# Two-layer diffusion transformer: from the mixer's output product to the router's logits in one stage, conditioning products on four column groups

## What was changed

The four blocks between the mixer and the routing become one, `mix_end`, which goes tile by tile and also makes the logits of each tile; the product's columns now come as both halves of one tile in turn. The rows of `v` are stored and the router's tables loaded there. The mixer's output is placed at the other end of SBUF. Each conditioning product now spreads its eight matmuls over four groups of 32 output partitions (`silu_c` is padded with zeros to 32 columns); ScalarE copies the 128 partitions out, and one more matmul with `group_rows` adds the four groups into two rows. Two conditioning products run in layer 0's `mix_end` and three in its routing, in place of two in the residual, two in the norm and one in the routing. The constants are loaded ahead of the first weights.

```diff
@@ Modulation @@
+    GROUPS = 4
     def product(self, pe, i):
+
         w = self.net.stream.take(pe, self.at[i])
+        if i and len(self.banks) == 1:
+            self.add_groups(pe, i - 1)
         if i >= len(self.banks):
             pe.wait_ge(self.s_raw, self.first + i - len(self.banks) + 1)
+        bank = self.banks[i % len(self.banks)]
         for c in range(KC):
-            mm = pe.matmul(self.net.ps[0:2, self.banks[i % len(self.banks)], :], self.net.silu_c[:, :, c], w[:, c, :], start=(c == 0), stop=(c == KC - 1))
+            g = c % self.GROUPS
+            mm = pe.matmul(self.net.ps[g * 32:(g + 1) * 32, bank, :], self.net.silu_c[:, :, c], w[:, c, :], start=(c < self.GROUPS), stop=(c >= KC - self.GROUPS))
         mm.then_inc(self.s_mm, 1)
+        if i and len(self.banks) > 1:
+            self.add_groups(pe, i - 1)
+        if i == self.count - 1:
+            self.add_groups(pe, i)
+
+    def add_groups(self, pe, i):
+        n = self.first + i
+        pe.wait_ge(self.s_part, n + 1)
+        pe.matmul(self.net.ps[0:2, self.banks[i % len(self.banks)], :], self.net.k("group_rows"), self.parts[:], start=True, stop=True).then_inc(self.s_sum, 1)
 
     def copy_out(self, act, i):
         n = self.first + i
+        if i:
+            self.row_out(act, i - 1)
         act.wait_ge(self.s_mm, n + 1)
+        act.activation(self.parts[:], self.net.ps[:, self.banks[i % len(self.banks)], :], ACT.Copy).then_inc(self.s_part, 1)
+        if i == self.count - 1:
+            self.row_out(act, i)
+
+    def row_out(self, act, i):
+        n = self.first + i
+        act.wait_ge(self.s_sum, n + 1)
         if n >= self.SLOTS:
             act.wait_ge(self.s_out[n % self.SLOTS], 16 * (n // self.SLOTS))
         act.activation(self.rows[:, n % self.SLOTS, :], self.net.ps[0:2, self.banks[i % len(self.banks)], :], ACT.Copy).then_inc(self.s_raw, 1)
...
@@ first_rows @@
+                    sp.dma_start(self.const[:], a["const"][:, 0:self.early]).then_inc(s_const, 16)
                     self.stream.load(sp, rows.end, 1)
...
-                    act.activation(self.silu_c[:], cT[:], ACT.Silu).then_inc(s_silu, 1)
+                    act.wait_ge(s_zero, 1)
+                    act.activation(self.silu_c[:, 0:2, :], cT[:], ACT.Silu).then_inc(s_silu, 1)
...
+                    pool.memset(self.silu_c[:], 0.0).then_inc(s_zero, 1)
...
@@ new @@
+    def plan_out(self, layer, n):
+        self.s_out = self.sem(None, "mixer_output")
+        return [self.stream.enter(self.a["mix_w_out"][layer][:, h * 512:(h + 1) * 512], KC, 512, self.s_out, 2 * (n - 1) + h + 1)
+                for h in range(2)]
+    def mix_end(self, layer, mixed, w_at, v, vT, router, tables, rows=None):
+        nc, a, ps = self.nc, self.a, self.ps
+        n = vT.shape[2] // P
+        groups = range(n // NL)
+        TB, WB, LB = 0, 2, 6
+        rw, rb = router
+        s_out = self.s_out
+        with ExitStack() as st:
+            oT = self.sb(st, "mixed_T", [P, KC, n * P])
+            g = self.sb(st, "gains", [P, 2, D])
+            gate = self.sb(st, "gate", [P, 2, D])
+            scale = self.sb(st, "scale", [P, 2, D])
+            shift = self.sb(st, "shift", [P, 2, D])
...
+            def row(group, part):
+                return bcast_rows(self.ada_dram[layer, group, part * D:(part + 1) * D], P)
+            with nc.Block() as block:
+                @block.sync
+                def _(sp):
+                    sp.dma_start(g[:, 0, :], bcast_rows(a["norm_mix_post"][layer], P)).then_inc(s_gate, 16)
+                    self.rows_stored(sp, layer, False, (2,))
+                    for i in groups:
+                        sp.dma_start(gate[:, i, :], row(i, 2)).then_inc(s_gate, 16)
+                    self.behind = w_at[-1] + 1
+                    self.stream.load(sp, self.behind, 1 if rows else 0)
+                    sp.dma_start(g[:, 1, :], bcast_rows(a["norm_ffn_pre"][layer], P)).then_inc(s_mod, 16)
+                    self.rows_stored(sp, layer, True, (0, 1))
+                    for i in groups:
+                        sp.dma_start(scale[:, i, :], row(i, 4)).then_inc(s_mod, 16)
+                        sp.dma_start(shift[:, i, :], row(i, 3)).then_inc(s_mod, 16)
+                    for to, of in tables:
+                        sp.dma_start(to, of).then_inc(s_rt, 16)
+                    sp.dma_start(rw[:], a["router_w"][layer].rearrange("(p c) e -> p c e", c=KC)).then_inc(s_rt, 16)
+                    sp.dma_start(rb[:], bcast_rows(a["router_b"][layer], P)).then_inc(s_rt, 16)
+                    if rows:
+                        rows.load_bias(sp)
+                    def store_v(i):
+                        sp.wait_ge(s_u, i + 1)
+                        sp.dma_start(self.v_dram[i * P:(i + 1) * P, :], v[:, i, :]).then_inc(s_v, 16)
+                    for i in range(n - 2):
+                        store_v(i)
+                    if rows:
+                        self.behind = rows.end
+                    self.stream.load(sp, self.behind, 1 if rows else 0)
+                    for i in range(n - 2, n):
+                        store_v(i)
+                    if rows:
+                        rows.store(sp)
+                    sp.wait_ge(s_rt, 64)
+                    sp.wait_ge(s_v, 16 * n)
+                if rows:
+                    @block.gpsimd
+                    def _(pool):
+                        rows.add_bias(pool)
+                @block.tensor
+                def _(pe):
+                    def turn(at, x):
+                        if at:
+                            pe.wait_ge(s_td, at)
+                            pe.wait_ge(s_ta, at)
+                        for c in range(KC):
+                            tr = pe.transpose(ps[:, TB + c // 4, (c % 4) * P:(c % 4 + 1) * P], x[:, c, :], self.k("ident"))
+                        tr.then_inc(s_t, 1)
+                    def product(i, half):
+                        if i >= 2:
+                            pe.wait_ge(s_taken, i - 1)
+                        pe.wait_ge(s_td, i + 1)
+                        pe.wait_ge(s_ta, i + 1)
+                        for c in range(KC):
+                            mm = pe.matmul(ps[:, WB + 2 * (i % 2) + half, :], oT[:, c, i * P:(i + 1) * P], w[half][:, c, :], start=(c == 0), stop=(c == KC - 1))
+                        mm.then_inc(s_out, 1)
+                    def turn_mixed(i):
+                        turn(i, mixed[:, i, :].rearrange("p (q c) -> p c q", c=KC))
+                    def turn_v(i):
+                        pe.wait_ge(s_u, i + 1)
+                        turn(n + i, v[:, i, :].rearrange("p (q c) -> p c q", c=KC))
+                    def logits(i):
+                        pe.wait_ge(s_td, n + i + 1)
+                        pe.wait_ge(s_ta, n + i + 1)
+                        for c in range(KC):
+                            mm = pe.matmul(ps[0:NE, LB, i * P:(i + 1) * P], rw[:, c, :], vT[:, c, i * P:(i + 1) * P], start=(c == 0), stop=(c == KC - 1))
+                    turn_mixed(0)
+                    turn_mixed(1)
+                    w = [self.stream.take(pe, at) for at in w_at]
+                    for i in range(n):
+                        for half in range(2):
+                            product(i, half)
+                            if 2 * i + half + 2 < n:
+                                turn_mixed(2 * i + half + 2)
+                        if i == 0:
+                            pe.wait_ge(s_rt, 64)
+                            if rows:
+                                rows.product(pe, 0)
+                        if i:
+                            if i > 1:
+                                logits(i - 2)
+                            turn_v(i - 1)
+                    logits(n - 2)
+                    if rows:
+                        for i in range(1, rows.count):
+                            rows.product(pe, i)
+                    turn_v(n - 1)
+                    logits(n - 1)
+                @block.scalar
+                def _(act):
+                    act.preload_act_table_set("natural_log_exp_and_others")
+                    chain = Chain(act, s_a)
+                    def turned(at, dst):
+                        act.wait_ge(s_t, at + 1)
+                        act.activation(dst, ps[:, TB + 1, :].rearrange("p (c t) -> p c t", c=4), ACT.Copy).then_inc(s_ta, 1)
+                    for i in range(n):
+                        turned(i, oT[:, 4:8, i * P:(i + 1) * P])
+                    for i in range(n):
+                        for half in range(2):
+                            act.wait_ge(s_out, 2 * i + half + 1)
+                            chain(act.activation(junk[:, half * 512:(half + 1) * 512], ps[:, WB + 2 * (i % 2) + half, :], ACT.Square, accum_out=ss[:, i, half:half + 1]))
+                        chain(act.activation(ss[:, i, 1:2], ss[:, i, 1:2], ACT.Identity, scale=1.0 / D, bias=self.k("eps")))
```

(152 more changed lines are left out.)

15 lines of the change are left out of this document (6 added, 9 removed).

## What the kernel has to compute

```python
for i in range(DEPTH):                 # DEPTH = 2, D = 1024, 256 latent and 256 context tokens, float32
    # six conditioning rows for each of latents (c) and context (c_ctx)
    shift1, scale1, gate1, shift2, scale2, gate2 = jnp.split((silu_c @ ada_w[i] + ada_b[i])[:, None, :], 6, axis=-1)
    u = rms_norm(h, norm_mix_pre[i]) * (1 + scale1) + shift1
    ...                                # layer 0: attn_mixer; layer 1: rec_mixer; both end with concatenate([...]) @ w_out
    h = h + gate1 * rms_norm(o, norm_mix_post[i])          # o is the mixer's output
    v = rms_norm(h, norm_ffn_pre[i]) * (1 + scale2) + shift2
    # moe_ffn: 64 experts, top 8
    scores = jax.nn.sigmoid((t @ router_w).astype(jnp.float32))
    ...
    h = h + gate2 * rms_norm(f, norm_ffn_post[i])
```

## Where the time went without the edit

| | |
|---|---|
| median of 3 runs | 2398.61 us (2394.76 to 2408.58) |
| the profiled execution | 2394.87 us, span 2393.0 us, mean granted clock 0.885 |
| PE busy | 1896.2 us (79%) |
| DVE busy | 794.0 us (33%) |
| ACT busy | 413.1 us (17%) |
| POOL busy | 246.7 us (10%) |
| L255 PE, the conditioning products | 384 matmuls, 181.1 us busy |
| L602 PE, dense products, the mixer's output among them | 448 matmuls, 158.6 us busy |
| `ring<-in_ada_w` | 24 loads of 2048 KB, median 10.1 us from issue to landing |

### Profiler output for the unedited kernel

The page is one execution under the profiler, slowest core; times in us unless marked ns, Lnnn a source line. Parts: engine busy times, 40 slices in busy tenths (PEclk is TensorE's granted clock), DMA queues, the critical chain, the costliest instruction groups (busy, mean ns, idle before and its releaser), DMA issues. The chain is left out here.

```text
span 2393.0 us, 24239 instructions
## 1 busy us (share of the span) xinstructions
PE 1896.2 (79%) x7064; PEld 883.1 (37%) x7064; DVE 794.0 (33%) x2489; ACT 413.1 (17%) x903; POOL 246.7 (10%) x375
## 2 busy tenths in 40 slices
PE   6878999647999999999585997655458787787774
PEld 1333774124444444444232543344233232232221
DVE  0234551455333333333084005454252211221114
ACT  2022550301111111111011002211101111111111
POOL 1000000101222122211000000000011111111110
PEclk9999999868999999999897998766769888898887
DMA  7323022427999999999483323110259999999965
GB/s 281 138 93 110 3 70 71 176 80 295 367 408 405 404 391 383 400 380 391 171 334 115 105 93 122 42 34 0 74 214 411 392 380 400 387 390 393 405 277 228
DMA packets 140092, 587.16 MB, mean 245 GB/s; under 512 B 27424, under 2 KB 33440, under 8 KB 89088
## 3 DMA queue, kind: packets, MB, share of 16 engines
q1 hardware_dynamic: 115680, 536.04, 56.7%
q0 software_dynamic: 24352, 50.38, 5.5%
HBM read 576.28 MB, written 47.81 MB: 261 GB/s over the span
## 5 line engine op out<-in xcount | busy, mean ns | idle before, releaser
L1426 PE MATMUL ps<-ring,x_T 128*128 128x512 f32 x576 | 262.8, 610 | 16.9 <-DMA ring<-in_exp_w_up 15.2
L255 PE MATMUL ps<-ring,silu_c 128*2 128x512 f32 x384 | 181.1, 633 | 61.8 <-DMA ring<-in_ada_w 23.2
L1429 PE MATMUL ps<-ring,x_T 128*64 128x512 f32 x480 | 139.8, 747 | 113.0 <-DMA ring<-in_exp_w_up 110.6
L1429 PE MATMUL ps<-ring_more,x_T 128*64 128x512 f32 x1024 | 226.8, 595 | 1.2 <-DMA ring_more<-in_exp_w_up 1.2
L1508 DVE TENSOR_TENSOR hidden<-silu,ps 128x256 f32<-128x256 f32 x83 | 35.0, 421 | 430.6 <-ACT silu L1565 430.6
L1426 PEld LDWEIGHTS ps<-ring,x_T 128*128 128x128 f32 x576 | 109.1, 194 | 142.6 <-issue 142.5
L602 PE MATMUL ps<-ring,uT 128*128 128x512 f32 (+2 forms) x448 | 158.6, 516 | 0.9 <-PEq L438 0.9
L1565 ACT ACTIVATE silu<-ps 128x256 f32<-128x256 f32 x83 | 31.9, 385 | 695.3 <-PE ps L1429 442.6
L1584 ACT ACTIVATE y<-ps 128x512 f32<-128x512 f32 x166 | 90.1, 594 | 251.8 <-PE ps L1451 146.2
L1448 PE MATMUL ps<-ring,hidden_T 128*128 128x512 f32 x288 | 129.7, 593 | 0.0
L1358 POOL TENSOR_TENSOR held<-const 128x1 f32<-128x1 f32 x165 | 32.5, 198 | 914.1 <-ACT y L1584 880.6
(11 more groups left out here) (346 smaller groups left out, 2226.8 us busy)
## 6 DMA issues: line engine op xcount, KB each, us to landing
ring<-in_exp_w_gate SPq DMA_DIRECT2D x64, 1024.0 KB, 11.0
ring<-in_exp_w_up SPq DMA_DIRECT2D x64, 1024.0 KB, 15.6
ring<-in_exp_w_down SPq DMA_DIRECT2D x64, 1024.0 KB, 22.5
ring_more<-in_exp_w_gate SPq DMA_DIRECT2D x64, 1024.0 KB, 15.0
ring_more<-in_exp_w_up SPq DMA_DIRECT2D x64, 1024.0 KB, 20.5
ring_more<-in_exp_w_down SPq DMA_DIRECT2D x64, 1024.0 KB, 9.5
ring<-in_ada_w SPq DMA_DIRECT2D x24, 2048.0 KB, 10.1
expert_rows<-expert_rows SPq DMA_DIRECT2D x12, 2048.0 KB, 11.9
```

Of the source, the lines that this page charges most:

```text
L255: mm = pe.matmul(self.net.ps[0:2, self.banks[i % len(self.banks)], :], self.net.silu_c[:, :, c], w[:, c, :], start=(c == 0), stop=(c == KC ...
L1426: mm = pe.matmul(ps[:, GUB, :], xT[:, of.j, c, :], gu[of.quarters[0]][:, c, :, :], start=(c == 0), stop=(c == KC - 1))
L1429: mm = pe.matmul(ps[halves[h], GUB, :], xT[:, of.j, c, halves[h]], gu[q][:, c, :, :], start=(c == 0), stop=(c == KC - 1))
```

## Expected

The prediction took the kernel, where the change acts, as a chain of separate stages; merging (55 + 30 us) and conditioning products (23 us), less 4 us in routing, save 104 us, giving 2295 us, range 2258 to 2332 us.

## Timing with the edit

The kernel now needs 2.7% less time.

The changed kernel took 2338.18 us (median of four runs, 2336.95 to 2339.88) against 2402.64 us of the kernel before on the same chip: a ratio of 0.973, 95% interval 0.9704 to 0.9755. That is 64 us less, where 104 us less was forecast, and outside the range of 2258 to 2332 us.

A forecast was written before the change was run, and what follows sets the result against it.

The forecast's parts named there:

- Merging, forecast 55 + 30 us: Mixer end to logits as one stage: layer 0 takes 80 us, 55 us less; layer 1 takes 45 us, 30 us less.
- 3 + 55 + 8 = 66 us: Layer 0's merged stage: 3 us first turns, 55 us products, 8 us other turns, logits and a conditioning product.
- The tail behind the last product: Merged stages, after the last product: square, gate, add, norm, modulate, turn and logits, counted as 14 us.
- The conditioning products, forecast 23 us: Four column groups side by side cut each product from about 7 to 2.5 us, plus 1.5 us summing; 23 us gained.
- 8 us were set for the first stage: First stage: 8 us gained by shorter conditioning products, where 64 matmuls had taken 30.26 us.
- For the first norm 5 us were set: First norm: 5 us gained by shorter conditioning products.
- The 10 us for layer 0's attention: Layer 0's attention: 10 us gained by shorter conditioning products.
- The routing of layer 0, forecast 4 us longer: Layer 0's routing: three products, two with weights issued only there, so the ranks wait some 4 us.
- The experts' loops, forecast unchanged: Experts' loops: bound by weight loads, so no change.

## Review

### Why the prediction was wrong

- **The main cause of the outcome.** The kernel became 64 us faster (ratio 0.973, 0.9704 to 0.9755) because the mixer's output product, the residual, the norm, the transposes and the logits run beside each other: that stage became 45.9 us shorter in layer 0 (135.3 to 89.4 us; 5.1 us of it by shorter conditioning products) and 26.8 us in layer 1 (75.1 to 48.3 us). With this merging alone, and the conditioning products as they were, the kernel took 2346.58 us, 53 us less than before. With the conditioning products on four column groups alone, and no merging, the time did not change: 2401.79 against 2399.54 us, ratio 1.0007 (0.9995 to 1.0019).
- **Merging, forecast 55 + 30 us: the mechanism was right, the sizes were 9 and 3 us too large.** In layer 0, TensorE waits 5.27 us for the router's bias, its tables and weights, behind the first tile's product, and the conditioning product behind that wait runs at the 1.2 GHz level, 3.65 us. The prediction had no term for this wait: up to the end of its products the stage took 73 us, where 3 + 55 + 8 = 66 us were counted, and the wait and the slower product are these 7 us. With the wait moved to the first logits, the kernel took 2332.34 us (ratio 0.9716, 0.97 to 0.9732) and the stage 83.8 us. The tail behind the last product was counted as 14 us and measured 16.3 and 15.4 us: in layer 0 the gate starts 2 us late, since VectorE first copies the turn of the tile before, and its last addition takes 2.18 us beside one of GpSimd's instead of 1.22 us; in layer 1 the last logits run at the 1.2 GHz level, 3.67 us and not 1.96 us.
- **The conditioning products, forecast 23 us: this step failed.** That the groups overlap was right: 16 matmuls took 7.03 us before and 1.96 us after, 3.6 times less. The Trainium skill, TensorEngine Tiling (Array Packing), in Theoretical Speedup, has "Up to 4×" for a dimension of at most 32, and the trace agrees. What failed is that this time was on the path. Of the 23 us, 8 us were set for the first stage, and 5.8 us came: its four products are bound by their weights, and GpSimd waits for the bias until 37.07 us, 3 us behind the last copy. For the first norm 5 us were set, and none came: its second product waits 13.26 us for its weights, and with the copies and adding matmuls around it this takes 7.4 us, where the old one took 8.4 us; 4 us were forecast for it (2.5 us and 1.5 us for the summing). The 10 us for layer 0's attention stood on no row. In the latents' norm the three old products ended at 165.8 us while VectorE worked to 177.36 us, so making them shorter could bring nothing.
- **A new wait that the prediction missed.** The old product needed one copy out of PSUM, and only GpSimd's addition and the store waited for it. The new one has a copy of the partial sums, which TensorE needs back for the adding matmul. ScalarE makes that copy where its program has it, behind its loop, so that TensorE stands 24.54 us in the latents' norm and 21.99 us in the convolution, and three products finish only after the loop: these stages became 5.4 us (33.0 to 38.4 us) and 6.0 us (32.0 to 38.0 us) longer. With ScalarE's copies moved into the gaps of its loop the kernel took 2327.94 us (ratio 0.9691, 0.9672 to 0.971), the latents' norm 33.6 us and the convolution's stage 29.9 us. The Trainium skill, TensorEngine Tiling (Array Packing), in PSUM Bottleneck, warns that after a fourfold speedup of TensorE the copy out of PSUM may become the limit. The trace agrees in part: it is not the 0.58 us of the copy that costs, but the place that it has in ScalarE's order.
- **The routing of layer 0, forecast 4 us longer: the number came, by luck.** From the exponential of the logits to the last operation on the slots it takes 38.1 us instead of 34.0 us. The ranks wait twice what was forecast: TensorE stands 7.95 us for `ada_w`, and they start 7.9 us later behind the exponential. Then 3.7 us come back, since they run at a mean granted clock of 0.85 instead of 0.50 (20 matmuls in 2.44 instead of 4.53 us), for which the prediction had no term.
- **The experts' loops, forecast unchanged, were right as bound by loads.** The largest wait of TensorE there, for `exp_w_up`, is 110.4 us and was 110.6 us. The lead over the kernel before falls by 1.7 us from layer 0's routing to layer 1 (41.0 to 39.3 us) and by 1.8 us from layer 1's logits to the end (59.7 to 57.9 us).
- **The sum, from the traces.** 45.9 + 26.8 us gained, 0.8 us lost ahead of the merged stage, 4.2 us in the routing, 6.5 us in layer 1's mixer, and about 3 us in the experts: 58 us, which is 2393.0 less 2335.1 us of the spans. Against the forecast, some 12 us are missing in the merged stages and some 30 us in the conditioning products.

### What to carry to other kernels

Before a shorter operation is entered as a gain, ask for each of its places which engine or load ends that stage: products 3.6 times as fast on the busiest engine were worth nothing (2401.79 against 2399.54 us) in a kernel where they stood beside loads and other engines' loops. A split that needs its partial sums back makes the engine that copies them a link of the chain, and then the copy's place in that engine's program order matters more than its length. When stages are merged, place each wait at its first use; a wait for four loads at once in the middle of the tensor work cost 5.3 us.

### What the runs showed that was not expected

Where the shorter products leave TensorE idle, its mean granted clock is lower. The stretch of the latents' norm (start and end, length, busy time and instructions of TensorE, its weight loads, VectorE, ScalarE and GpSimd, then the granted clock, the DMA engines' busy share and GB/s), before:

```profile
140.00:180.00 40.00, 26.47 (x84) 9.11 (x82) 17.86 (x27) 13.23 (x43) 4.87 (x3) 0.87 0.32 111
```

and after:

```profile
140.00:180.00 40.00, 11.34 (x62) 3.92 (x54) 14.71 (x26) 14.27 (x45) 3.76 (x3) 0.67 0.24 85
```

The mean clock falls from 0.87 to 0.67 of 2.4 GHz where TensorE's busy time falls from 26.47 to 11.34 us. Over the whole execution it is 0.885 before, 0.862 with the groups alone and 0.895 with the merging alone. The conditioning product at 385.39 us took 3.65 us behind an idle stretch of 5.27 us and 1.96 us in the kernel that has no such stretch. So an idle stretch cost more than its own length here: with the wait gone, its 5.27 us and 1.7 us of the product behind it are gone. That kernel's stage is 5.6 us and not 7.0 us shorter, since in its execution the first tile's product took 8.24 us instead of 7.03 us.
